# HGRN slots with the transposes of y behind the second chunk's state and both output rows behind o

### What is the reference?

```python
def hgrn_chunk(s0, q, k, v, logf):
    g_cum = jnp.cumsum(logf, axis=1)
    g_last = g_cum[:, -1]
    q_dec = q * jnp.exp(g_cum)
    k_dec = k * jnp.exp(-g_cum)
    a = jnp.einsum('bthk,bshk->bhts', q_dec, k_dec)
    a = jnp.where(jnp.tril(jnp.ones((c, c), dtype=bool)), a, 0.0)
    o = jnp.einsum('bhts,bshv->bthv', a, v) + jnp.einsum('bthk,bhkv->bthv', q_dec, s0)
    k_end = k * jnp.exp(g_last[:, None] - g_cum)
    s1 = s0 * jnp.exp(g_last)[..., None] + jnp.einsum('bshk,bshv->bhkv', k_end, v)
    return s1, o
...
    o = rms_norm(o, g_norm) * jax.nn.silu(heads(hg))      # the gated rows y
...
    x = x + jnp.concatenate([y_conv, y_hgrn], axis=-1) @ w['w_out']
```

### What was edited?

The order of TensorE's and ScalarE's programs in a slot changes; the operations stay the same. On TensorE the transposes of y(q-1) stand behind the state of the second chunk, and both output rows of q-1 behind o of q. In slots with head projections the second zq and the next g stand ahead of the second chunk's state as before. On ScalarE the copy of y stands behind the second silu and the gate's silu in those slots.

```diff
--- before.py
+++ after.py
@@ -945,24 +945,18 @@
                     chunk_state(q, 0)
                     if two:
                         head("zq", i)
+                        head("zq", i + 1)
+                        rows_proj("g", q + 1)
+                    elif nxt:
+                        rows_proj("v", q + 1)
+                    chunk_state(q, 1)
                     if q >= 1:
                         y_transposes(q - 1)
                     if two:
-                        head("zq", i + 1)
-                    elif nxt:
                         rows_proj("v", q + 1)
-                    if two:
-                        rows_proj("g", q + 1)
-                    chunk_state(q, 1)
-                    if two:
-                        rows_proj("v", q + 1)
-                        outs(q)
-                        if q >= 1:
-                            out_proj(q - 1, 0)
-                            out_proj(q - 1, 1)
-                    else:
+                    outs(q)
+                    if q >= 1:
                         out_proj(q - 1, 0)
-                        outs(q)
                         out_proj(q - 1, 1)
                 y_transposes(HQ - 1)
                 out_proj(HQ - 1, 0)
@@ -1368,10 +1362,10 @@
                         head_tanh(i + 1)
                         head_silu(i)
                         state_copy(2 * q)
+                        head_silu(i + 1)
+                        gate_silu(q + 1)
                         if q >= 1:
                             y_copy(q - 1)
-                        head_silu(i + 1)
-                        gate_silu(q + 1)
                         head_log(i)
                         head_log(i + 1)
                         head_exps(i)
```

### What did one profiled run look like?

One profiled execution on the slowest core, in us unless ns is written; L12 is line 12 of the kernel. 1 busy time (PEld: TensorE's weight loads), 2 busy tenths in 40 slices (PEclk: granted clock), 3 DMA queues, 4 the chain that ended last, 5 costly groups with the idle time before them and its releaser, 6 DMA issues.

```text
span 1921.4 us, 26876 instructions; the slowest of 8 cores (1908.2 to 1921.4 us)
## 1 busy us (share of the span) xinstructions
PE 1601.6 (83%) x9368; PEld 795.5 (41%) x9368; DVE 838.8 (44%) x1279; ACT 583.9 (30%) x1136; POOL 253.0 (13%) x340
## 2 busy tenths in 40 slices
PE   4999999999948963788885547777669999999996
PEld 2444444444426651344442323433334444434443
DVE  2543345443464542556653013434335344453446
ACT  4411111111135433654553325434353101111123
POOL 3200000000064011222212300000041000000003
PEclk9999999999968986899996768888789999999999
DMA  9531204400041009100004920000081402133013
GB/s 206 119 45 23 34 1 66 66 1 1 9 95 45 26 5 152 33 23 23 4 12 93 161 69 1 1 1 0 1 121 34 67 1 34 17 54 62 1 45 137
DMA packets 67814, 90.68 MB, mean 47 GB/s; under 512 B 4580, under 2 KB 48356, under 8 KB 67677
## 3 DMA queue, kind: packets, MB, share of 16 engines
q0 software_dynamic: 46960, 53.67, 18.7%
q1 hardware_dynamic: 20724, 35.30, 5.9%
HBM read 126.58 MB, written 16.04 MB: 74 GB/s over the span
## 4 chain that ended last, share of the span: by engine, by line
PE 70%; DMA 8%; ACT 7%; DVE 6%; issue 6%; POOL 2%; DVEq 0%; ACTq 0%; POOLq 0%; SPq 0%
PE ps_pd_f L696 16%; PE ps_pg_f L664 16%; PE ps_pu_f L676 16%; PE ps_a_pA L1100 3%; PE ps_a_pA L1023 3%; PE ps_c_pc L781 2%; DMA sb_ktm<-ck_in 2%; PE ps_hb L857 2%; PE ps_hb L847 2%; DMA sb_wu_f<-w1u 2%; DMA sb_win<-w_in 1%; PE ps_hb L924 1%; DVE sb_scr L1494 1%; PE ps_c_pG L740 1%; PE ps_c_pV L745 1%
## 5 line engine op out<-in xcount | busy, mean ns | idle before, releaser
L664 PE MATMUL ps_pg_f<-sb_xnT_f,sb_wg_f 128*128 128x512 bf16 (+1 forms) x1760 | 354.4, 345 | 7.0 <-ACT sb_xnT_f L1131 5.5
L676 PE MATMUL ps_pu_f<-sb_xnT_f,sb_wu_f 128*128 128x512 bf16 (+1 forms) x1760 | 350.0, 342 | 1.4 <-DVE sb_hT_f L1518 1.4
L696 PE MATMUL ps_pd_f<-sb_wd_f,sb_hT_f 128*128 128x512 bf16 (+1 forms) x1496 | 339.7, 379 | 3.6 <-DVE sb_xres L1547 3.2
L1161 ACT ACTIVATE sb_sg_f<-ps_pg_f 128x512 f32<-128x512 f32 (+1 forms) x220 | 114.8, 522 | 747.1 <-PE ps_pg_f L664 741.1
L1518 DVE TENSOR_TENSOR sb_hT_f<-sb_sg_f,ps_pu_f 128x512 bf16<-128x512 f32 (+1 forms) x220 | 130.3, 593 | 466.0 <-PE ps_pu_f L676 450.9
L1547 DVE SCALAR_TENSOR_TENSOR sb_xres<-ps_pd_f,sb_xres 128x512 f32<-128x512 f32 (+1 forms) x408 | 275.5, 689 | 66.3 <-PE ps_pd_f L696 33.7
L664 PEld LDWEIGHTS ps_pg_f<-sb_xnT_f,sb_wg_f 128*128 128x128 bf16 x1760 | 151.2, 98 | 177.2 <-issue 17.0
L676 PEld LDWEIGHTS ps_pu_f<-sb_xnT_f,sb_wu_f 128*128 128x128 bf16 x1760 | 150.9, 98 | 167.5 <-issue 2.9
L696 PEld LDWEIGHTS ps_pd_f<-sb_wd_f,sb_hT_f 128*128 128x128 bf16 (+1 forms) x1496 | 142.5, 98 | 187.8 <-issue 28.7
L1494 DVE SCALAR_TENSOR_TENSOR sb_scr<-sb_xres,sb_rstd,sb_gb 128x1024 bf16<-128x1024 f32 x68 | 100.2, 1482 | 112.6 <-POOL sb_rstd L468 66.7
L1122 ACT ACTIVATE sb_scr<-sb_xres 128x1024 bf16<-128x1024 f32 x85 | 89.8, 1057 | 53.3 <-DVE sb_xres L1547 33.5
(11 more groups left out here) (211 smaller groups left out, 1618.4 us busy)
## 6 DMA issues: line engine op xcount, KB each, us to landing
y_out<-sb_yb_f SPq DMA_DIRECT2D x16, 512.0 KB, 2.7
sb_xres<-x_in SPq DMA_DIRECT2D x3, 2048.0 KB, 21.0
sb_wd_f<-w1d POOLq DMA_DIRECT2D x5, 1024.0 KB, 10.8
sb_wd_f<-w2d POOLq DMA_DIRECT2D x5, 1024.0 KB, 8.9
sb_wg_f<-w1g POOLq DMA_DIRECT2D x4, 1024.0 KB, 13.8
sb_wu_f<-w1u POOLq DMA_DIRECT2D x4, 1024.0 KB, 18.0
xn_dram<-sb_c_xg SPq DMA_DIRECT2D x4, 1024.0 KB, 4.8
sb_hxg<-xn_dram SPq DMA_DIRECT2D x4, 1024.0 KB, 7.1
```

The source lines that it names most:

```text
L664: mm = e.matmul(pg[b][:, 0:n], lhsT=wgs[s][:, k, fi * 128:(fi + 1) * 128], rhs=xnT[:, k, c0:c0 + n], start=(k == 0), stop=(k == KC - 1))
L676: mm = e.matmul(pu[b][:, 0:n], lhsT=wus[s][:, k, fi * 128:(fi + 1) * 128], rhs=xnT[:, k, c0:c0 + n], start=(k == 0), stop=(k == KC - 1))
L696: mm = e.matmul(pd[d % 3][0:rows, :], lhsT=hT[i % 2][:, fi, lc:lc + rows], rhs=wds[s][:, fi, dh * 512:(dh + 1) * 512], start=(fi == 0), st ...
L1161: e.activation(out=sg[b][:, 0:n], in_=pg[b][:, 0:n], func=AF.Silu).then_inc(s_sg, 1)
```

### How fast was the old version?

| what | before |
|---|---|
| time, median of 3 runs | 1927.44 us (1922.41 to 1941.52) |
| profiled execution, its own time | 1923.0 us |
| its span on the slowest core | 1921.4 us |
| TensorE busy over the span | 1601.6 us (83%) |
| HGRN, 778 to 1040 us: span | 262.00 us |
| HGRN: TensorE, VectorE, ScalarE, GpSimd busy | 224.18, 150.28, 127.91, 59.26 us |
| HGRN: mean granted TensorE clock | 0.94 of full speed |

### What did the forecast say?

The order of work, not its amount, sets the pace in nine HGRN slots without head projections. Four slots at 2.4 us and five at about 1.3 give 16 us, less 3 us for collisions: 13 us less, 1913 us, range 1901 to 1925.

### Faster or slower?

Faster: a run takes 0.7% less time than it did.

| what | before | after |
|---|---|---|
| time, median of 20 runs each | 1929.12 us | 1913.62 us |
| ratio of the times | | 0.993 (95% interval 0.9906 to 0.9954) |
| profiled execution, its own time and span | 1923.0, 1921.4 us | 1933.6, 1932.1 us |
| HGRN loop, median of the 8 cores | 260.5 us (258.1 to 260.9) | 248.0 us (247.1 to 249.2) |

The kernel became 0.7% faster, or 13.5 us by the ratio. It is 12.5 us shorter, so it holds nearly the whole difference. The profiled execution after was a long one: its slowest core, core 6, entered the loop at 792.48 us and core 0 of the same execution at 776.30.

A forecast was written before the change was run, and what follows sets the result against it.

The forecast's parts named there:

- collisions: HGRN loop: 3 us taken off the 16 us gain for new collisions, leaving 13 us less.
- Time and size: Whole kernel: 1913 us, range 1901 to 1925, with 13 us less; within 1% given 0.78.
- What follows HGRN passed the gain on: After HGRN: the weights that follow load only when HGRN is over, so its gain is passed on.
- The chain after the change: Slots without head projections: squares of o start some 5.4 us behind the gated rows instead of 7.8.
- all 12 waits for the gated rows: Nine HGRN slots without head projections: TensorE stops for the previous slot's gated rows, 12 waits costing 18.7 us.
- The sum: HGRN: 2.4 us in each of four slots, about 1.3 in five, 16 us; less 3 us, 13 us.
- slots with head projections are full on TensorE and gain little: HGRN slots with head projections: TensorE is full there, so the new order gains little.
- v at the low clock: v projection behind the pause: takes 3.07 us against 1.73; the change lets it run in the pause.
- The way to the other side: VectorE adds both later output rows ahead of the next gated rows, delaying each about a microsecond; time 1933 us.

### Why was the prediction right, and where its sum was not?

**The main cause was order.** Before, o of a slot without head projections had to wait on TensorE for the transposes of the gated rows, the v projection, the second chunk's state and one output row. The squares of o, and with them the next gated rows, came 7.8 us behind the gated rows of the slot before in slot 10; after the change 4.95 us. Over the nine slots without head projections this link became 17.6 us shorter; new collisions took part of it back. With only the output rows put behind o, the HGRN loop fell from 260.5 to 250.5 us, 10.0 of the 12.5 us that the whole change brought (248.0 us). TensorE's waits in the loop fell from 35.45 to 25.59 us on the two cores read (core 1 before, core 6 after), and that is 9.9 us of the gain. The rest, 2.5 us, is the same matmuls at a somewhat higher clock (0.94 instead of 0.93). It is a balance: 4.5 us were gained in the last slot, where the granted clock rose from 0.68 to 0.89, and 2.4 us lost in the first eight slots, where it fell.

**Time and size: right.** Forecast was 1913 us with 13 us less in HGRN; measured were 1913.62 us and 12.5 us. What follows HGRN passed the gain on, as forecast: the kernel gained 13.5 us by the ratio.

**The chain after the change: right, nearly to size.** The forecast put the squares 5.4 us behind the gated rows (2.7 us to the copy of the first state, an estimated 2.7 us for v's copy, the second state and its copy). Measured: 2.69 us (958.94 to 961.63) and 2.26 us (961.63 to 963.89). One reading behind it was off: the forecast put all 12 waits for the gated rows, 18.7 us, into the nine slots without head projections. Nine of them, 13.7 us, lie there; two lie in slots 12 and 13, and one behind the last o, where it stayed after the change.

**The sum: right in total, wrong in its parts.** The forecast gave four slots 2.4 us and five 1.3 us, 16 us together, took off 3 us for collisions, and expected little in slots with head projections. What it priced is the link from the end of the gated rows to the first square of o. On the same two cores that link became shorter by 2.8 to 3.0 us in slots 2, 6 and 10, by 1.0 to 1.1 us in slots 3, 7, 11, 14 and 15, and by 3.6 us in the last: 17.6 us, a little more than forecast. The step that failed is what stood beside it, "slots with head projections are full on TensorE and gain little" with 3 us for collisions. Three things came instead:

- Where TensorE is full, an output row moved behind o is still ahead of the next projections, and o there comes a row later. Slots 4 and 8, the first with full head projections, lost 3.3 us so. With the transposes alone moved, the intervals that end there stayed at 19.7 and 20.0 us; with the output rows alone moved, they grew to 21.4 and 21.7 us, as in the whole change.
- Output rows that came late held the gated rows back on VectorE in slots 2, 6 and 14, 3.9 us together (below).
- Slot 13, which has a few head projections, gained 2.0 us. With the transposes alone moved it gained as much, with the rows alone nothing.

17.6 less 3.3 less 3.9 and 2.0 more is 12.4 us. So the collisions were more than twice what was taken off, and it is in part luck that the total came so near to 13 us.

The last slot, priced at 1.3 or 2.4 us, fell by 5.6 us, counted from its first transpose. Of these, 4.5 us are the same matmuls at a granted clock of 0.89 instead of 0.68. With the new order in it alone it fell by only 3.2 us (21.1 to 17.9); the other 2.4 us came with the row moved behind o of the slot before.

**"v at the low clock": real, and taken off the chain, not removed.** The forecast counted v's 3.07 us against 1.73 us as part of the gain. In slot 10, the one that the forecast read, v still took 3.37 us after the change; it ran in the pause, so that its length no longer counted. The clock as a rival cause of the gain was tried by itself: with eight needless matmuls in each pause and the old order kept, the loop took 254.2 us instead of 260.5, at a granted clock of 0.97 on the core read. So a higher clock in the old order was worth some 6 us of the loop, with what the needless matmuls themselves cost already taken off. The change, at 0.94, did not get there that way and was still 6.2 us shorter. How the two would divide if the clock were held high in both orders was not tried.

In the trace the clock fell where TensorE had waited. Ahead of the 3.07 us projection in slot 10 of the kernel before, it had waited 2.23 us for the copy of k, run 0.38 us and waited 1.87 us more; eight matmuls of the same shape took 1.73 us in slot 9, where no such waits preceded them. The granted clock was 0.58 over the first and 1.00 over the second. The Trainium skill, TensorE: Matmul & The Clock Gate, "What's actually happening", says that the throttled clock is the default and activity releases it. The trace agrees, with 3.07 against 1.73 us, and so does the filled pause, with 0.97 instead of 0.93 over the loop.

**The way to the other side: it came in four slots, and not in the others.** The forecast's counter-case was that both output rows, now later, would hold the next gated rows back on VectorE by about a microsecond each time. From the moment the row factors of the norm were ready to the start of the gated rows, slots 1 to 15 took 0.24 us before. After the change it was 1.5 us in slot 2, 1.9 us in slot 6, 1.1 us in slot 14 and 1.8 us in the last slot (0.6 us before); in the other slots from 1 to 15 it was 0.24 to 0.26 us. In the four late slots the first output row ran at the low clock: 1.61 and 1.91 us for its two halves in slot 6, against 1.04 and 1.03 us in slot 10. On core 0 of the same execution slot 10 was late by 1.8 us and slot 6 was not. So the low clock, which no longer mattered for v, mattered where it fell on the output rows.

### What carries over to other kernels?

When several engines pass a recurrence round, look for the work that stands in an in-order queue in front of the link of the recurrence without being needed by it, and put it behind that link, into the wait that the link starts. Price it by the distance between two links, not by the engine's busy time, and ask for each slot where the moved work lands: in a wait it is free as long as it ends before the next link is ready, and in a full slot it comes back in full. Here two moves that shorten the same link brought 10.0 and 7.9 us alone and 12.5 us together.

### What did the runs show that was not expected?

- Adding 72 matmuls that compute nothing needed (eight ahead of the transposes in each of the nine slots without head projections, the old order kept) made the loop 6.3 us shorter (260.5 to 254.2 us), at a granted clock of 0.97 instead of 0.93.
- In the last slot the clock mattered more than anywhere: 0.68 granted before, with 15.95 us of TensorE busy, and 0.89 after, with 11.42 us for the same matmuls.
- The HGRN loop varies little over the eight cores of one execution: 247.1 to 249.2 us after, against 258.1 to 260.9 us before. With the transposes alone moved the spread was wider, 251.4 to 255.2 us. Its medians rank the orders where the 95% intervals of the times overlap.
